# Own share of a token shift written by ScalarE as it empties banks

### What is the reference?

```python
def causal_dwconv(x, w, b):                      # width 4
    y = lax.conv_general_dilated(x, w[:, None, :], window_strides=(1,), padding=[(K - 1, 0)], ...)
    return y + b

def token_shift_mix(z, mu):
    prev = jnp.pad(z, ((0, 0), (1, 0), (0, 0)))[:, :-1]
    return z + (prev - z) * mu

z = token_shift_mix(z, mu)                       # r, k, v and the three low-rank inputs wd, ad, gd
a = jax.nn.sigmoid(a0 + ad @ a2)
g = jax.nn.sigmoid(gd) @ g2
kk = k * k_k                                     # per head
kk = kk / jnp.maximum(jnp.sqrt(jnp.sum(kk * kk, axis=-1, keepdims=True)), 1e-12)
k = k * (1 + (a - 1) * k_a)
```

### What was edited?

ScalarE, when it has copied a pair out of its bank, reads the bank again and writes (1 - mu) z to the shift's destination, one operation for each of the two tiles. The vector engine's shift is then one operation per tile that adds mu times the previous token. Likewise ScalarE writes the convolution's last-token tap with its bias, and, from `k`, KK, its square and BON = 1 + (a - 1) ka. Three sets of small constants (1 - mu, ka/2 and 1 - ka/2) are worked out once at the start. Counts of the semaphore lora_act go from 10 to 14 per layer, as BON adds four.

```diff
+            def evac_shared(l, k, z, own):
+
+                g = PAIRS * l + k
+                act.wait_ge(pair_done, g + 1)
+                A(z, duo(g % 4), ACT.Identity)
+                for m in range(2):
+                    i = A(own[:, m, :], duo(g % 4)[:, m, :], ACT.Identity, scale=sm[:, REST + 14 * l + 2 * k + m:REST + 14 * l + 2 * k + m + 1])
+                i.then_inc(bank_free[g % 4], 1)
...
-                            i = A(G[:, 2 * k + m, :], duo(k)[:, m, :], ACT.Identity, bias=sm[:, CSH + 2 * k + m:CSH + 2 * k + m + 1])
+                            at = 2 * k + m
+                            A(G[:, at, :], duo(k)[:, m, :], ACT.Identity, bias=sm[:, CSH + at:CSH + at + 1])
+                            own = YA[:, m, :] if k == 0 else K_[:, m, :]
+                            i = A(own, duo(k)[:, m, :], ACT.Identity, scale=sm[:, REST + at:REST + at + 1], bias=sm[:, CSR + at:CSR + at + 1])
...
+                def conv_begun(k):
+
+                    g = PAIRS * l + LR + k
+                    act.wait_ge(pair_done, g + 1)
+                    A(ZX[:, 2 * k:2 * k + 2, :], duo(g % 4), ACT.Identity)
+                    for m in range(2):
+                        j = 2 * k + m
+                        i = A(XC[:, j, :], duo(g % 4)[:, m, :], ACT.Identity, scale=col(l, "cw", 12 + j), bias=col(l, "cb", j))
+                    i.then_inc(bank_free[g % 4], 1)
...
-                evac(l, 2, G[:, 4:6, :])
+                evac_shared(l, 2, G[:, 4:6, :], K_[:, 2:4, :])
...
-                evac(l, 4, G[:, 8:10, :])
+                act.wait_ge(lora_act, 14 * l + 8)
+                for j in range(4):
+                    A(BON[:, j, :], AB[:, j, :], ACT.Identity, scale=sm[:, HKA + 4 * l + j:HKA + 4 * l + j + 1],
+                      bias=sm[:, OKA + 4 * l + j:OKA + 4 * l + j + 1]).then_inc(lora_act, 1)
+                evac_shared(l, 4, G[:, 8:10, :], R_[:, 2:4, :])
                 next_high(4)
-                evac(l, 5, G[:, 10:12, :])
+                if l:
+                    act.wait_ge(vf_moved, 1)
+                evac_shared(l, 5, G[:, 10:12, :], V_[:, 0:2, :])
+                act.wait_ge(kk_raw, 4 * l + 4)
+                for j in range(4):
+                    A(KK[:, j, :], K_[:, j, :], ACT.Copy, scale=col(l, "kk", j))
+                    i = A(E[:, j, :], K_[:, j, :], ACT.Square, scale=col(l, "kk", j))
+                i.then_inc(kk_sq, 1)
                 act.wait_ge(lora_mm, 3 * l + 3)
...
-                evac(l, LR, ZX[:, 0:2, :])
+                conv_begun(0)
                 half_pairs_high(4, 6)
-                act.wait_ge(kk_raw, 4 * l + 4)
-                A(E[:, :, :], KK[:, :, :], ACT.Square).then_inc(kk_sq, 1)
-                evac(l, LR + 1, ZX[:, 2:4, :])
+                conv_begun(1)
...
             def shift(src, dst, n, l, mu, out=None):
-                V.tensor_tensor(dst[:, :, 1:S], src[:, :, 0:S - 1], src[:, :, 1:S], ALU.subtract).then_inc(step, tick(n_step))
-                V.tensor_scalar(dst[:, :, 0:1], src[:, :, 0:1], -1.0, None, ALU.mult).then_inc(step, tick(n_step))
-                after()
                 for j in range(n):
-                    i = V.scalar_tensor_tensor(dst[:, j, :], dst[:, j, :], col(l, "mu", mu + j), src[:, j, :], ALU.mult, ALU.add)
+                    i = V.scalar_tensor_tensor(dst[:, j, 1:S], src[:, j, 0:S - 1], col(l, "mu", mu + j), dst[:, j, 1:S], ALU.mult, ALU.add)
...
-                shift(G[:, 2:6, :], K_, 4, l, 2)
+                shift(G[:, 2:6, :], K_, 4, l, 2, kk_raw)
                 early_low(4)
-                after()
-                for j in range(4):
-                    V.tensor_scalar(KK[:, j, :], K_[:, j, :], col(l, "kk", j), None, ALU.mult).then_inc(kk_raw, 1)
...
-                dve.wait_ge(lora_act, 10 * l + 8)
+                dve.wait_ge(lora_act, 14 * l + 12)
...
-                for j in range(4):
-                    V.tensor_scalar(BON[:, j, :], AB[:, j, :], -1.0, col(l, "ka", j), ALU.add, ALU.mult).then_inc(step, tick(n_step))
-                after()
-                V.scalar_tensor_tensor(K_, BON[:, :, :], 1.0, K_, ALU.add, ALU.mult).then_inc(step, tick(n_step))
+                dve.wait_ge(kk_sq, l + 1)
+                V.tensor_tensor(K_, BON[:, :, :], K_, ALU.mult).then_inc(step, tick(n_step))
...
-                for j in range(4):
-                    V.tensor_scalar(XC[:, j, :], ZX[:, j, :], col(l, "cw", 12 + j), col(l, "cb", j), ALU.mult, ALU.add).then_inc(step, tick(n_step))
```

More of the change, by code:

```diff
@@ L274, in trunk_kernel @@
         CEN = sb("CEN", [P, P])
-        sm = sb("sm", [P, 92])
+        sm = sb("sm", [P, 160])
         CSIL, NLAM, N8, SUBG, ONE1 = 0, 8, 10, 18, 20
@@ L279, in trunk_kernel @@
         FH, LSUM1, CSH = 68, 80, 88
+        REST, HKA, OKA, CSR = 92, 120, 128, 136
         ps = ctx.enter_context(nc.psum_tensor("ps", [P, 8, 512], F32))
@@ L615, in _ @@
                     pool.wait_ge(bon_biased, 4 * l + 2 * b + 2)
-                    pool.wait_ge(lora_act, 10 * (l + 1))
+                    pool.wait_ge(lora_act, 14 * (l + 1))
                     pool.tensor_tensor(BON[:, 2 * b:2 * b + 2, :], BON[:, 2 * b:2 * b + 2, :], GG[:, 2 * b:2 * b + 2, :],
@@ L714, in _ @@
                     half_pairs_high(2 * (1 - LR), 2 * (3 - LR))
-                    evac(l, 0, G[:, 0:2, :])
+                    evac_shared(l, 0, G[:, 0:2, :], YA[:, 0:2, :])
                     act.wait_ge(zv_up, 4)
                     A(RT[:, :], ps[:, 6, 0:S], ACT.Copy).then_inc(zv_up, 1)
-                    evac(l, 1, G[:, 2:4, :])
+                    evac_shared(l, 1, G[:, 2:4, :], K_[:, 0:2, :])
                     next_high(1)
-                evac(l, 2, G[:, 4:6, :])
+                evac_shared(l, 2, G[:, 4:6, :], K_[:, 2:4, :])
                 next_high(2)
@@ L726, in _ @@
                 A(YA[:, 1, :], YA[:, 1, :], ACT.Copy, scale=0.5, bias=0.5).then_inc(lora_t, 1)
-                evac(l, 3, G[:, 6:8, :])
+                evac_shared(l, 3, G[:, 6:8, :], R_[:, 0:2, :])
                 next_high(3)
@@ L737, in _ @@
                     A(COS[:, :], YB[:, 1, :], ACT.Sin).then_inc(pre_act, 1)
-                base = 10 * l
                 for i, (dst, h) in enumerate(((LD, 0), (AB, 4))):
@@ L755, in _ @@
                     next_high(5)
-                evac(l, 6, G[:, 12:14, :])
+                evac_shared(l, 6, G[:, 12:14, :], V_[:, 2:4, :])
                 if l:
@@ L1177, in _ @@
                         V.tensor_scalar(PH[:, n, :], PR[:, n, COL["w0"]:COL["w0"] + 20], 0.5, None, ALU.mult).then_inc(step, tick(n_step))
+                        V.tensor_scalar(sm[:, REST + 14 * n:REST + 14 * n + 14], col(n, "mu", 0, 14), -1.0, 1.0, ALU.mult, ALU.add).then_inc(step, tick(n_step))
+                        V.tensor_scalar(sm[:, HKA + 4 * n:HKA + 4 * n + 4], col(n, "ka", 0, 4), 0.5, None, ALU.mult).then_inc(step, tick(n_step))
+                        V.tensor_scalar(sm[:, OKA + 4 * n:OKA + 4 * n + 4], col(n, "ka", 0, 4), -0.5, 1.0, ALU.mult, ALU.add).then_inc(step, tick(n_step))
                     for n in range(8, FIRST):
@@ L1191, in _ @@
                     dve.wait_ge(cw_mm, 1)
-                    V.tensor_copy(sm[:, CSH:CSH + 4], ps[:, 5, 0:4]).then_inc(cw_ready, 1)
+                    V.tensor_copy(sm[:, CSH:CSH + 4], ps[:, 5, 0:4]).then_inc(step, tick(n_step))
+                    after()
+                    V.tensor_tensor(sm[:, CSR:CSR + 4], sm[:, CSH:CSH + 4], sm[:, REST:REST + 4], ALU.mult).then_inc(cw_ready, 1)
                 def half_pairs_low(a, b):
@@ L1909, in _ @@
                         product(l, k, H)
-                pe.wait_ge(lora_act, 10 * l + 4)
+                pe.wait_ge(lora_act, 14 * l + 4)
                 for j in range(4):
@@ L1916, in _ @@
                     product_split(l, LR)
-                    pe.wait_ge(lora_act, 10 * l + 8)
+                    pe.wait_ge(lora_act, 14 * l + 8)
                     pe.wait_ge(zv_ready, 1)
@@ L1928, in _ @@
                 pe.wait_ge(kk_sq, l + 1)
-                pe.wait_ge(lora_act, 10 * l + 10)
+                pe.wait_ge(lora_act, 14 * l + 14)
                 for b in range(2):
```

### What does the profiler show before the change?

How to read it: one execution, slowest core, us unless ns; L and a number is a source line. 1 busy time by engine, 2 the same in 40 slices (tenths; PEclk the granted TensorE clock), 3 DMA queues, 4 the chain that set the end, 5 groups by cost and what they waited for, 6 DMA issues and landing times.

```text
span 1073.2 us, 24060 instructions
## 1 busy us (share of the span) xinstructions
PE 1048.6 (98%) x10020; PEld 960.4 (89%) x10020; DVE 849.4 (79%) x1255; ACT 581.9 (54%) x894; POOL 118.9 (11%) x138
## 2 busy tenths in 40 slices
PE   7899999999999999999999999999999999999997
PEld 6789988787788999999989999778877999999997
DVE  5798998786687889987669899968667878888763
ACT  2266577622555666663455575773327466666433
POOL 0100000056002000001120000003530200000001
PEclk9999999999999999999999999999999999999999
DMA  9956455443246666668965546452515565545651
GB/s 367 351 198 230 169 177 229 184 159 140 99 175 258 213 238 214 239 232 289 317 185 199 194 165 237 158 205 73 218 61 198 196 236 196 182 175 191 227 206 40
DMA packets 42088, 215.07 MB, mean 200 GB/s; under 512 B 8336, under 2 KB 8976, under 8 KB 22672
## 3 DMA queue, kind: packets, MB, share of 16 engines
q1 hardware_dynamic: 30480, 171.85, 43.6%
q0 software_dynamic: 11520, 41.95, 11.1%
HBM read 212.21 MB, written 1.05 MB: 199 GB/s over the span
## 4 chain that ended last, share of the span: by engine, by line
PE 86%; DVE 6%; DMA 4%; ACT 2%; SPq 1%; issue 1%; POOL 0%; DVEq 0%; ACTq 0%
PE ps L1811 17%; PE ps L1809 17%; PE ps L1810 17%; PE ps L2001 6%; PE ps L2005 6%; PE ps L1999 6%; PE ps L1829 3%; PE ps L2108 2%; DMA TK<-wmod_dram 2%; DMA mring<-wmod_dram 2%; DVE macc L1122 2%; PE ps L2286 1%; PE ps L1767 1%; PE ps L2099 1%; PE ps L1956 1%
## 5 line engine op out<-in xcount | busy, mean ns | idle before, releaser
L975 ACT ACTIVATE WH<-ring 128x1024 fp32r<-128x1024 f32 x144 | 151.8, 1059 | 164.2 <-PE ps L1811 155.9
L1653 DVE TENSOR_TENSOR WLO<-ring,WH 128x1024 fp32r<-128x1024 f32 x144 | 175.3, 1232 | 67.4 <-ACT WH L975 67.4
L1811 PE MATMUL ps<-HH,WLO 128*128 128x256 f32 x736 | 208.1, 283 | 0.0
L1810 PE MATMUL ps<-HL,WH 128*128 128x256 f32 x736 | 206.6, 281 | 0.0
L1809 PE MATMUL ps<-HH,WH 128*128 128x256 f32 x736 | 205.0, 278 | 0.0
L1811 PEld LDWEIGHTS ps<-HH,WLO 128*128 128x128 f32 x736 | 138.7, 188 | 0.0
L1809 PEld LDWEIGHTS ps<-HH,WH 128*128 128x128 f32 x736 | 138.5, 188 | 0.0
L1810 PEld LDWEIGHTS ps<-HL,WH 128*128 128x128 f32 x736 | 138.0, 188 | 0.0
L573 POOL DMA_DIRECT2D mring<-wmod_dram x80 | 43.2, 540 | 757.5 <-DVE macc L1122 452.4
L1122 DVE SCALAR_TENSOR_TENSOR macc<-mring,sm,macc 128x1024 f32<-128x1024 f32 x70 | 96.5, 1379 | 18.6 <-DMA mring<-wmod_dram 16.3
L1811 PE MATMUL ps<-GH,WLO 128*128 128x256 f32 x384 | 108.3, 282 | 0.0
(11 more groups left out here) (404 smaller groups left out, 2488.5 us busy)
## 6 DMA issues: line engine op xcount, KB each, us to landing
ring<-wmain_dram SPq DMA_DIRECT2D x150, 1024.0 KB, 4.9
mring<-wmod_dram POOLq DMA_DIRECT2D x80, 512.0 KB, 5.0
G<-wmod_dram SPq DMA_DIRECT2D x3, 1024.0 KB, 9.3
R<-wmod_dram SPq DMA_DIRECT2D x2, 1024.0 KB, 18.4
TK<-wmod_dram SPq DMA_DIRECT2D x2, 1024.0 KB, 20.0
X<-x_t_dram SPq DMA_DIRECT2D x1, 1024.0 KB, 5.0
R<-wmod_dram SPq DMA_DIRECT2D x2, 512.0 KB, 12.0
y_dram<-H SPq DMA_DIRECT2D x4, 256.0 KB, 2.2
```

What stands on the lines that cost most here:

```text
L975: A(WH[:, n % 2, part], ring[:, b, part], ACT.Copy).then_inc(hi_ready, 1)
L1653: V.tensor_tensor(WLO[:, n % 2, part], ring[:, b, part], WH[:, n % 2, part].bitcast(F32), ALU.subtract).then_inc(lo_ready, 1)
L1810: MM(out, w_high[:, at], low, start=False, stop=False, skip_group_check=True)
L1811: return MM(out, w_low[:, at], high, start=False, stop=stop, skip_group_check=True)
```

### What were the times without the change?

| | before |
|---|---|
| time, median of 3 runs | 1076.56 us (1075.05 to 1077.13) |
| the profiled execution: its time, its span | 1074.97 us, 1073.2 us |
| TensorE matmul busy | 1048.6 us, 98% |
| vector engine busy | 849.4 us, 79% |
| ScalarE busy | 581.9 us, 54% |
| GpSimd busy | 118.9 us, 11% |
| granted TensorE clock, mean | 0.998 |

### What was predicted before the run?

The prediction took the kernel as bound by TensorE, busy 98% of the span. Its terms, 1.4 + 0.4 + 0.8 + 0.4, made 3.0 us more; it forecast 1079.4 us, between 1076.2 and 1082.2 us.

### Did it help?

About level: a run takes 0.42% more time than it did.

The changed kernel took 1080.99 us (median of 7 runs, 1078.9 to 1082.42) against 1076.24 us for the kernel before (7 runs, 1075.05 to 1077.51): a ratio of 1.0042 with a 95% interval of 1.003 to 1.0054. It is slower. The profiled execution took 1079.98 us with a span of 1078.2 us.

The account below looks back on a forecast made before the run.

Parts of the forecast that it names:

- the tanh of the low-rank inputs: Input projections, both layers: ScalarE's tanh comes later, worth about 0.2 us a layer, 0.4 us in the sum.
- the convolution's tap: Layer 1: ScalarE's two tap products come ahead of the weight conversion the vector engine idles for, 0.8 us more.
- the 9 us per layer taken off the vector engine: Shift subtractions, KK, BON and first tap removed, some 9 us per layer; none stands right ahead of a waiting matmul.
- The rival that the prediction named: Later token mixing: the vector engine's chain shortens and ScalarE's delay is absorbed, 1074 us; chance of faster 0.09.
- Layer 0, the first pair of weights that is multiplied in high and low halves: Ten operations ahead of GG start the conversion 2.8 us later; less 1.4 leaves a wait of about 1.4 us.
- the term of 0.4 us: Layer 1: the same ten operations meet the same idle time but more slack behind it, about 0.4 us.

### Why was the prediction right or wrong?

The forecast was slower, 1079.4 us, and the kernel is slower: 1080.99 us against 1076.24 us in the first comparison, 1079.64 us against 1076.96 us in a repetition. The forecast's sum was 3.0 us; the traces give 3.6 us for the same terms, and two of them were mis-sized (below). On the median of 1076.56 us the sum gives 1079.6 us, not 1079.4. That 1079.4 lies so near the second median is luck, since single executions of the changed kernel spread by 3.5 and 4.2 us.

**The main cause.** The kernel became slower because the change put small operations ahead of work on ScalarE that TensorE waits for: the conversions of the weights and the tanh of the low-rank inputs. ScalarE works its program in order. In two traces of the changed kernel the five stages of the input projections in which it acts grew by 3.60 and 3.56 us in sum; with the same operations, but KK and its square moved behind the next conversions, they grew by 1.42 us only, and the median was 1076.82 us, within the measurement's uncertainty of the kernel before (ratio 1.0005, interval 0.9995 to 1.0014). So 2.2 of the 3.6 us came from the order alone. The other 1.4 us are the tanh, 0.8 us, and the convolution's tap, 0.65 us: the first is gone when the own share of the shift, ScalarE's (1 - mu) z, alone goes back to the vector engine, the second when the tap alone does.

**What the vector engine was spared brings nothing: the result was right, one detail was not.** The prediction said that none of the 9 us per layer taken off the vector engine stands right ahead of a matmul that waits. Its busy time did fall, by 15.7 us over both layers (7.9 us a layer, a little less than the 9), yet in the kernel before with some 6 us a layer left out on the vector engine, and nothing added elsewhere, the median was 1076.3 us against 1076.47 us. That trace shows the missed detail: the narrow shift does stand ahead of the low half of the activations (HGL) in layer 1, for which TensorE waited 0.4 us before, and leaving out its subtraction shortened that stage by 0.71 us. In the changed kernel this gain was cancelled, as the own share delayed the shift's start: counted from the norm's sum ahead of the stage, the vector engine began HGL at 13.94 us (562.94 less 549.00) where it had begun at 14.03 us. Elsewhere it waited longer for ScalarE, 4.00 us for one conversion in layer 1 where it had waited 1.18 us. The rival that the prediction named, a shorter chain in the later stages of the token mixing that would bring 1074 us, did not come: in two traces of the changed kernel the stretch from behind the first pair of halved weights to the gated MLP was 0.04 and 0.29 us shorter than before in layer 0, and the stretch from the end of the input projections to the gated MLP was 0.07 us longer and 0.03 us shorter in layer 1.

**Layer 0, the first pair of weights that is multiplied in high and low halves: right.** The prediction shifted the conversion by 2.8 us (ten operations at 0.39 us, less 1.1 us of idle time), took off 1.4 us of slack and left 1.4 us. The conversion started at 77.60 instead of 74.80 us, and the stage grew by 1.35 us. The operations took 0.40 us each, from one start to the next. The Trainium skill, in "ScalarE: Activation LUTs", section "What ACT_TABLE_LOAD costs", gives an operation with one per-partition operand as 280 ns plus 0.833 ns per column, overlapping its neighbour by 93 ns; for 256 columns an estimate of 0.49 us, or 0.40 us in a row, and the trace's 0.50 us and 0.40 us agree.

**Layer 1, the same operations: right mechanism, the term of 0.4 us was mis-sized.** The prediction gave these ten operations 0.4 us in layer 1, for more slack behind the conversion. The conversion did come 2.7 us later (19.02 us behind the start of the low-rank products, 16.29 us before), but the stage grew by 0.84 us, or 0.77 us without the 0.07 us by which its boundary is blurred. The slack had not been worked out from rows. The timeline before, with the conversion, the low half and the first matmul that uses both:

```profile
591.65 2.01 ACT L705 ACTIVATE WC<-ring 128x1024 fp32r<-128x1024 f32 x2
...
592.74 2.36 DVE L1201 TENSOR_TENSOR RLO<-ring,WC 128x1024 fp32r<-128x1024 f32 x2
...
596.12 0.29 PE L1809 MATMUL ps<-HG,WC 128*128 128x256 f32 x1
```

And after:

```profile
597.86 2.01 ACT L718 ACTIVATE WC<-ring 128x1024 fp32r<-128x1024 f32 x2
...
598.95 2.36 DVE L1234 TENSOR_TENSOR RLO<-ring,WC 128x1024 fp32r<-128x1024 f32 x2 [1.65 <-ACT WC L718]
...
600.32 0.36 PE L1835 MATMUL ps<-HG,WC 128*128 128x256 f32 x1 [0.56 <-DVE RLO L1234]
```

After, where TensorE waits, the matmul starts 2.46 us behind the conversion's start (1.05 us for the first half, 1.2 us for the low half's first part, 0.2 us of starts between them). Before, it started 4.47 us behind it. So the slack was 2.0 us, and 2.7 less 2.0 leaves 0.7 us; the prediction's 0.4 us implied a slack of 2.4 us.

**The tap's two operations: right, 0.65 us for 0.8 us.** The prediction put them ahead of the conversion in layer 1 for which the vector engine already waits. With the tap alone given back to the vector engine, that stage fell from +0.65 to +0.01 us and none of the other four moved by more than 0.03 us.

**The tanh of the low-rank inputs: mis-sized, 0.2 us a layer.** It measured 0.42 us in layer 0 and 0.34 us (0.41 us by the same boundary) in layer 1. In layer 0 six own shares stand ahead of it: its last operation ended at 54.10 us instead of 51.62 us, and the low-rank products started at 54.31 us, after a wait of 0.3 us. With the own share alone given back, both stages had their old length. Both mis-sized terms together are 0.8 us (0.76 against 0.4 us for the tanh, 0.84 against 0.4 us for the conversion in layer 1); the tap and the first term came 0.2 us under, which makes 3.6 of 3.0 us.

**The rest, up to 5.0 us between the two profiled executions, is no work of the change as far as the traces go.** The gated MLP of layer 0 was 1.61 us longer: there the vector engine waits for blocks of w_mod in front of its low halves, one of them landed late (a wait of 2.62 us, 0.66 us for the same block before), and TensorE then waited 1.3 us for the low half of the MLP's weights (WLO). In a second trace of the same kernel this stage was 0.07 us longer than before and had no such wait. With the own share alone given back the wait for WLO was 4.0 us, and this execution, at 1083.48 us, was the slowest of the ten of that kernel, whose median was 1076.93 us. What sets the landing of those blocks was not tried. The ratios of the two comparisons, 1.0042 and 1.0031, both hold 3.6 us (1.0033) in their intervals.

**Order and rule.** "TensorE: Matmul & The Clock Gate" in the Trainium skill, in the section "Architectural detail: the array is 16× 32×32, not 1× 128×128", says that ScalarE and the vector engine take their queues strictly first in, first out. By that rule a conversion can't overtake eight small operations that stand ahead of it, and the kernel with those eight moved behind the conversions agrees: same instructions, 2.2 us less in two stages.

### What carries over to other kernels?

An engine busy 54% of the span can still be the wrong place for more work: look at what stands behind the insertion point in its stream, and at how much slack that has until TensorE needs it. Price each insertion as operations times their step (0.40 us here), less the idle time ahead, less the slack behind; where it doesn't fit, move it behind the item that others wait for. And before relieving an engine, look at what it waits for: with 6 us a layer taken off the vector engine and nothing added, this kernel's median did not move (1076.3 us against 1076.47 us).

### What did the runs show that was not expected?

The same copy of half the partitions took different times in different executions, with the same work around it. The vector engine's line in the timeline of the changed kernel, layer 0, both copies together:

```profile
267.02 1.66 DVE L1590 COPY TK<-TK 64x256 f32<-64x256 f32 x2
```

And in the kernel in which the vector engine makes KK again and ScalarE squares it at its old place:

```profile
266.08 2.66 DVE L1590 COPY TK<-TK 64x256 f32<-64x256 f32 x2
```

TensorE waited 1.6 us for it in the second and 0.7 us in the first. Why is open. This copy and the late blocks of w_mod are two places where the kept traces differ without the change having a part in it; single executions of one kernel spread by 2.5 to 8 us here, and how much of that these two make was not measured. It is why a difference of 0.6 us was read from stages of the trace and not from medians.

A wait of TensorE can cost more than its length. In the kernel with only the own share of the shift given back to the vector engine, TensorE stood for 4.0 us in the gated MLP of layer 0, up to 516.77 us. The granted clock was 0.50 from 515 to 520 us (the lower level, 1.2 GHz), 0.83 from 520 to 525 us and 1.00 again after that. Its matmuls followed each other every 0.21 us until 521.64 us, and every 0.12 us from then on, so these 4.9 us of work would have taken some 2.7 us: an estimate of 2.2 us beside the wait, and the stage was 6.57 us longer than before.
